# Expert products of a hybrid block stack: gate table spread over the first pass, activations parked in DRAM, two passes instead of one

## The diff under test

The early blocks, their plain matmuls and `hT32` go, and so does the table stage. The alternating loop becomes two passes.

**First pass, all of expert_u.** 128 blocks in two-part form. Blocks 0 to 11 (`EARLY` = 12) come before the transposes, as `mm3` of 256 columns; ahead of block 0 ScalarE makes the first parts of blocks 0 and 1 before it copies out the value banks `Hp`. The other 116 (`BULK`) are as in the old loop. GpSimd makes all second parts, in three slots of `wsplit` (1 to 3). The gelu of each block goes to one of four slots, and SP writes it to DRAM (`acts_parked`, 128 KB a block), except for the last four.

**The table within the first pass.** Group g (four tokens) belongs to block 2 + 112g/64 of the 116. In its turn m VectorE makes the one-hots of the groups of block m + 2: `ones_bank` (second key, in PSUM), `hot_a` (first key), and `hot_b`, the product of `ones_bank` with the gate's two parts side by side (1024 elements). `iota` lies in a PSUM bank too. TensorE does four two-part-ready matmuls of 256 columns ahead of block m, into two of four banks. Each bank holds two tokens, and for each the products with the gate's first and second part. ScalarE copies the low half into the table (two tokens, step 1024 bytes), VectorE adds the high half.

**Second pass, all of expert_v.** 128 blocks, from the last four of the first pass (`KEPT`) on. VectorE makes every second part and weighs; SP loads expert_v and the parked activations, into four slots each.

```diff
-PRELOAD = 48
+PRELOAD = 96
-EARLY, BEFORE = 16, 8
-V_RING = 16
+EARLY = 12
+BULK = NKEYS - EARLY
+KEPT = 4
+TOGETHER = 4
+HOT_GROUPS = S // TOGETHER
+FIRST_HOT, HOT_SPAN = 2, 112
...
+        iota_bank, ones_bank = PS[2][:, 0:NKEYS], PS[3][:, :].rearrange("p (t n) -> p t n", t=TOGETHER)
+        def hot_block(g):
+            return FIRST_HOT + g * HOT_SPAN // HOT_GROUPS
+        def gates_of(g, n):
+            at = TOGETHER * g + 2 * n
+            return gates[:, :, at:at + 2].rearrange("p i t -> p t i")
+        def u_slot(n):
+            return n % 3 + 1
...
+            for n in range(RAW, NKEYS):
+                sp.wait_ge(u_lo, n - 2 if n >= RAW + 3 else u_slot(n) + 1)
+                sp.dma_start(raw0[:, u_slot(n), :], expert_u[n]).then_inc(landed[u_slot(n)], 16)
+                for done in range(3) if n == RAW else [n - 6]:
+                    park_a(done)
...
+                sp.wait_ge(v_lo, e - 3)
+                load_v(e, s, v_block(e))
+                sp.wait_ge(a_mul, e - 3)
+                load_a(s, v_block(e))
...
+            def gate_products(g):
+                pe.wait_ge(hot_made, g + 1)
+                if g >= 2:
+                    pe.wait_ge(hot_out, 2 * (g - 1))
+                for j in range(TOGETHER):
+                    half = slice(j % 2 * 2 * NKEYS, (j % 2 + 1) * 2 * NKEYS)
+                    ins = mm(hot_banks(g)[j // 2][:, half], hot_a[:, g % 2, j, :],
+                             hot_b[:, g % 2, j, :, :].rearrange("p b n -> p (b n)"), True, True)
+                ins.then_inc(hot_full, 1)
...
+            for m in range(BULK):
+                for g in hot_groups_at(m):
+                    gate_products(g)
+                times_u(m)
+            pe.wait_ge(hot_out, 2 * HOT_GROUPS)
+            for e in range(4):
+                times_v(e, e, start=e == 0)
+            with pe.Fori(1, NKEYS // 4 - 1) as i:
+                for s in range(4):
+                    times_v(i * 4 + s, s)
...
+            for n in range(NKEYS):
+                pool.wait_ge(e_hi, n + 1)
+                pool.tensor_tensor(wsplit[:, u_slot(n), 1, :], u_raw(n), f32(wsplit[:, u_slot(n), 0, :]), ALU.subtract).then_inc(u_lo, 1)
...
+            for n in range(2):
+                first_part_of_u(n)
             for t in range(T):
                 for h in range(2):
                     wait_wide_done(act, "xv0", t, h)
                     act.activation(Hp[:, t, h * 512:(h + 1) * 512], PS[2 * t + h][:, :], ACT.Copy).then_inc(wide_out, 1)
...
+            for m in range(BULK):
+                for g in hot_groups_at(m):
+                    act.wait_ge(hot_full, g + 1)
+                    for half, b in enumerate(hot_banks(g)):
+                        act.activation(gates_of(g, half), hot_halves(b)[:, :, 1, :], ACT.Copy).then_inc(hot_lo, 1)
+                wait_a_slot(n)
+                act.wait_ge(a_full, m + 1)
+                act.activation(a, PS[m % 2][:, S:2 * S], ACT.Copy).then_inc(a_lo, 1)
+                if n + 3 < NKEYS:
+                    first_part_of_u(n + 3)
+                else:
+                    first_part_of_v(n + 3 - NKEYS)
+                act.wait_ge(a_sum, m + 1)
+                act.activation(a, a, ACT.Gelu_apprx_tanh).then_inc(a_gelu, 1)
...
+            def make_hots(g):
+                tokens = slice(TOGETHER * g, TOGETHER * (g + 1))
+                all_keys = iota_bank.unsqueeze(1).to_broadcast([P, TOGETHER, NKEYS])
+                key = lambda row: eT[:, row, tokens].unsqueeze(2).to_broadcast([P, TOGETHER, NKEYS])
+                dve.tensor_tensor(ones_bank, all_keys, key(1), ALU.is_equal).then_inc(ones_made, 1)
+                if g >= 2:
+                    dve.wait_ge(hot_full, g - 1)
+                dve.tensor_tensor(hot_a[:, g % 2, :, :], all_keys, key(0), ALU.is_equal)
+                dve.wait_ge(ones_made, g + 1)
+                dve.tensor_tensor(hot_b[:, g % 2, :, :, :], ones_bank.unsqueeze(2).to_broadcast([P, TOGETHER, 2, NKEYS]),
+                                  eT[:, 2:4, tokens].rearrange("p b t -> p t b").unsqueeze(3).to_broadcast([P, TOGETHER, 2, NKEYS]),
+                                  ALU.mult).then_inc(hot_made, 1)
+            def gates_out(g):
+                for n, b in enumerate(hot_banks(g)):
+                    dve.wait_ge(hot_lo, 2 * g + n + 1)
+                    dve.tensor_tensor(gates_of(g, n), hot_halves(b)[:, :, 0, :], gates_of(g, n), ALU.add).then_inc(hot_out, 1)
+            for m in range(BULK):
+                for g in hot_groups_at(m):
+                    gates_out(g)
+                add_halves(m)
+                for g in hot_groups_at(m + FIRST_HOT):
+                    make_hots(g)
...
```

More of the change, by code:

```diff
@@ L751, in _ @@
             load_turns(CHOICE + RAW, FIRST2)
[L753 to L760 removed]
+            for n in range(RAW):
+                sp.wait_ge(*lo_made(FIRST2 - RAW + n))
+                sp.dma_start(sb_raw(n), expert_u[n]).then_inc(first_landed[n], 16)
             for t in range(T):
@@ new lines, in times_v @@
+            def times_v(e, s, start=False, stop=False):
+                pe.wait_ge(v_lo, e + 1)
+                pe.wait_ge(a_w, e + 1)
+                for t in range(T):
+                    for h in range(2):
+                        ins = mm3(PS[4 + 2 * t + h][:, :], lambda a: wexp[:, s % 2, a, tok(t)],
+                                  lambda b: wsplit[:, s, b, h * 512:(h + 1) * 512], start, stop, skip_group_check=True)
+                        if stop:
+                            ins.then_inc(wide_done, 1)
@@ L1546, in _ @@
+            with pe.Fori(1, NKEYS // 4 - 1) as i:
+                for s in range(4):
+                    times_v(i * 4 + s, s)
+            for e in range(NKEYS - 4, NKEYS):
+                times_v(e, e % 4, stop=e == NKEYS - 1)
             pe.wait_ge(in_memT, 64)
@@ L2096, in _ @@
+            for e in range(3, 8):
+                first_part_of_v(e)
+            before = v_landed(8)[1] - 2 * 16
+            assert all(v_landed(e)[1] == 16 * (e // 4) + (before if e % 4 == 0 else v_landed(e % 4)[1]) for e in range(8, NKEYS))
+            with act.Fori(2, NKEYS // 4) as i:
+                for s in range(4):
+                    act.wait_ge(a_v, i * 4 + (s - 3))
+                    first_part(s, (landed[s], i * 16 + v_landed(s)[1]), raw0[:, s, :])
             limit[0] = len(UNITS)
-            split_to(FIRST2 + 1)
@@ new lines, in weigh @@
+            def weigh(e, s, b, turn=0):
+                if isinstance(e, int) and e < KEPT:
+                    a = w = a_slots[e]
+                    dve.wait_ge(a_gelu, BULK - KEPT + e + 1)
+                else:
+                    a, w = a_rows[s], act_e[:, s % 2, :]
+                    dve.wait_ge(a_landed[s], turn)
+                g = gates[:, bass.ds(b, 1), :] if not isinstance(b, int) else gates[:, b:b + 1, :]
+                dve.tensor_tensor(w.unsqueeze(1), a.unsqueeze(1), g, ALU.mult).then_inc(a_mul, 1)
+                if not isinstance(e, int) or e >= 2:
+                    dve.wait_ge(a_v, e - 1)
@@ new lines, in _ @@
+            second_part(2, 2)
+            for e in range(2, 8):
+                weigh(e, e % 4, v_block(e), 16 * (e // 4))
+                second_part((e + 1) % 4, e + 1)
+            with dve.Fori(2, NKEYS // 4 - 1) as i:
+                for s in range(4):
+                    weigh(i * 4 + s, s, i * 4 + (s - KEPT), i * 16)
+                    second_part((s + 1) % 4, i * 4 + (s + 1))
+            for e in range(NKEYS - 4, NKEYS):
+                weigh(e, e % 4, v_block(e), 16 * (e // 4))
+                if e + 1 < NKEYS:
+                    second_part((e + 1) % 4, e + 1)
```

484 lines of the change are left out of this document (162 added, 322 removed).

## The computation

```python
q = (ht @ w_q).reshape(T, 8, 256)
s1 = einsum('thd,nd->thn', q[..., :128], sub_k1); s2 = ... q[..., 128:], sub_k2
v1, i1 = top_k(s1, 16); v2, i2 = top_k(s2, 16)
cand = v1[..., :, None] + v2[..., None, :]; vals, pos = top_k(cand, 16)
experts = (i1 * 128 + i2) at pos; gates = softmax(vals)
a = einsum('cd,chkd->chk', x, expert_u[experts])
out = einsum('chk,chkd->cd', gelu(a) * gates, expert_v[experts])
```

## Where the time went without the edit

| | us |
|---|---|
| median of 3 runs | 1742.88 (1742.87 to 1743.2) |
| profiled execution, from first to last instruction (span) | 1740.9 |
| TensorE busy | 1729.7 (99%) |
| VectorE, ScalarE, GpSimd busy | 1197.6, 997.0, 469.7 |
| early blocks and table, by the first matmuls | 318.8 to 434.7 |
| 112 u blocks and 128 v blocks | 434.7 to 1098.7 |
| TensorE's granted clock | 1.00 throughout |

### Profiler output for the unedited kernel

How to read it: one execution, slowest core, us unless ns; L and a number is a source line. 1 busy time by engine, 2 the same in 40 slices (tenths; PEclk the granted TensorE clock), 3 DMA queues, 4 the chain that set the end, 5 groups by cost and what they waited for, 6 DMA issues and landing times.

```text
span 1740.9 us, 30193 instructions
## 1 busy us (share of the span) xinstructions
PE 1729.7 (99%) x10568; PEld 1525.5 (88%) x10568; DVE 1197.6 (69%) x2467; ACT 997.0 (57%) x1680; POOL 469.7 (27%) x233
## 2 busy tenths in 40 slices
PE   9999999999999999999999999999999999999998
PEld 8997999899788888888888888877899988989997
DVE  6758759899755555555555555876779965769974
ACT  6568664398355555555555555666566645556654
POOL 1120177198044444444444444000000000000000
PEclk9999999999999999999999999999999999999999
DMA  8561555411565555565556665644455564535562
GB/s 309 201 230 45 189 187 187 155 37 58 199 203 192 188 189 191 193 192 188 189 191 240 238 211 190 242 164 146 165 193 194 194 204 147 182 129 186 194 205 74
DMA packets 84717, 313.67 MB, mean 180 GB/s; under 512 B 9360, under 2 KB 9488, under 8 KB 83216
## 3 DMA queue, kind: packets, MB, share of 16 engines
q1 hardware_dynamic: 82768, 304.18, 52.3%
q10 hardware_dynamic: 1856, 8.23, 1.3%
HBM read 304.78 MB, written 7.60 MB: 179 GB/s over the span
## 4 chain that ended last, share of the span: by engine, by line
PE 95%; ACT 2%; DVE 1%; issue 1%; DMA 0%; POOL 0%; ACTq 0%; DVEq 0%; POOLq 0%
PE bank L862 90%; PE bank L1486 3%; PE bank L1266 1%; DVE wsplit L2198 0%; ACT probs L1864 0%; ACT wsplit L1712 0%; DMA X<-x 0%; PE bank L917 0%; PE bank L1128 0%; PE bank L929 0%; DMA raw<-expert_u 0%; PE bank L1079 0%; POOL wsplit L1681 0%; ACT H L1746 0%; ACT HT L1770 0%
## 5 line engine op out<-in xcount | busy, mean ns | idle before, releaser
L862 PE MATMUL bank<-HT,wsplit 128*128 128x256 f32 (+1 forms) x4940 | 713.8, 303 | 1.0 <-DVE wsplit L2198 0.4
L862 PEld LDWEIGHTS bank<-HT,wsplit 128*128 128x128 f32 x4940 | 665.0, 189 | 54.1 <-issue 4.5
L1681 POOL TENSOR_TENSOR wsplit<-raw,wsplit 128x1024 fp32r<-128x1024 f32 x111 | 277.2, 2497 | 381.7 <-ACT wsplit L2061 381.7
L862 PE MATMUL bank<-wsplit,wexp 128*128 128x512 f32 x1536 | 371.0, 392 | 0.3 <-DVE wexp L2795 0.3
L2061 ACT ACTIVATE wsplit<-raw 128x1024 fp32r<-128x1024 f32 x238 | 240.2, 1053 | 181.8 <-PE bank L862 176.6
L862 PEld LDWEIGHTS bank<-wsplit,wexp 128*128 128x128 f32 x1536 | 280.2, 188 | 56.6 <-DVE wsplit L2770 2.5
L2770 DVE TENSOR_TENSOR wsplit<-raw,wsplit 128x1024 fp32r<-128x1024 f32 x127 | 156.5, 1233 | 108.5 <-ACT wsplit L2061 107.8
L1712 ACT ACTIVATE wsplit<-raw 128x1024 fp32r<-128x1024 f32 x146 | 154.3, 1059 | 97.1 <-PE bank L862 96.0
L2198 DVE TENSOR_TENSOR wsplit<-raw,wsplit 128x1024 fp32r<-128x1024 f32 x124 | 151.5, 1234 | 68.7 <-ACT wsplit L1712 67.5
L2198 DVE TENSOR_TENSOR wsplit<-raw1b,wsplit 128x1024 fp32r<-128x1024 f32 x101 | 121.4, 1220 | 39.8 <-ACT wsplit L1712 39.4
L1712 ACT ACTIVATE wsplit<-raw1b 128x1024 fp32r<-128x1024 f32 x102 | 107.4, 1059 | 67.7 <-PE bank L862 63.4
(11 more groups left out here) (324 smaller groups left out, 2050.3 us busy)
## 6 DMA issues: line engine op xcount, KB each, us to landing
raw<-weights SPq DMA_DIRECT2D x148, 512.0 KB, 4.2
raw<-expert_v SPq DMA_DIRECT2D x127, 512.0 KB, 3.4
raw<-expert_u SPq DMA_DIRECT2D x119, 512.0 KB, 3.6
raw1b<-weights SPq DMA_DIRECT2D x102, 512.0 KB, 4.2
raw1a<-weights SPq DMA_DIRECT2D x48, 512.0 KB, 4.4
early_u<-expert_u SPq DMA_DIRECT2D x5, 512.0 KB, 3.5
raw1a<-expert_u SPq DMA_DIRECT2D x4, 512.0 KB, 4.5
parked<-memT SPq DMA_DIRECT2D x1, 2048.0 KB, 7.3
```

What stands on the lines that cost most here:

```text
L862: ins = pe.matmul(out, lhsT, rhs, start=start, stop=stop, **kw)
L1681: pool.tensor_tensor(wsplit[:, s, 1, :], raw0[:, s, :], f32(wsplit[:, s, 0, :]), ALU.subtract).then_inc(u_lo, 1)
```

## Timing with the edit

Slower: a run takes 0.99% more time than it did.

The changed kernel takes 1760.17 us (median of 4 runs, 1759.79 to 1760.59), against 1742.88 before: ratio 1.0099, interval 1.0085 to 1.0114. It is 1% slower, and the forecast of 1758.0 is 2.2 us away. The profiled execution spans 1758.8 us, against 1740.9.

The account below looks back on a forecast made before the run. TensorE, busy 1729.7 of 1740.9 us, was taken as the bound, with GpSimd pacing the table stage. 41 us less work, outweighed by waits at selection and pair, made 15.4 us more: 1756.3 execution, forecast 1758, range 1726 to 1786.

Parts of the forecast that it names:

- Part 1: TensorE's work through the experts: 739 us against 780, so 41 us less if nothing waits.
- Part 2: The start: ScalarE makes a first part before copying the value banks, so memory's transposes wait; cost 2.1 us.
- Part 3: Selection: VectorE's two-operand operations and GpSimd's second parts take turns; it ends at 367.5, TensorE waits about 6 us.
- Part 4: Table in the u pass: VectorE's one-hot pair comes at +3.20 us, TensorE waits 0.87 us 48 times, 42 us.
- rival (a): Table stage: VectorE is ahead, TensorE never waits for a pair, but the selection is hindered; 1716 us, chance 0.10.
- Part 5: Table additions on ScalarE and VectorE fall while VectorE awaits the next block's end: nothing, at most up to 25 us.
- rival (d): Strided additions make VectorE the table stage's bound, or TensorE starves a few tenths a block; 1768 to 1795, chance 0.18.
- Part 6: The v stage, 128 blocks: VectorE's 2.3 us a block fits under 2.74, so nothing; bound 12 us.
- Part 7: Transfers, with parking adding 128 KB to each 512: nothing, and 10 us at most.
- The sum: First full block ends 371.4, u pass 392 us to 763, v stage 351 to 1114; execution 15.4 us longer.
- Rival (b): Table as forecast but selection not hindered by GpSimd: 11 us earlier, 1747 us, chance 0.15.
- Rival (c): Neither the selection's nor the pair's wait occurs, the plan as drawn: 1705 us, chance 0.05.

Follow-up runs that it names:

- experiment 1: Changed kernel with three gate groups' one-hot pairs made ahead instead of two (FIRST_HOT 3): 1723.18 us, ratio to before 0.9885.
- experiment 7: Kernel of experiment 6 with ScalarE's four activation copies moved ahead of its first part of the second early block: 1703.63 us, ratio to before 0.9775.
- experiment 2: Changed kernel with GpSimd's second parts from the third early block held until the selection is done, ScalarE's exponentials moved ahead: 1764.15 us, ratio to before 1.0121.
- experiment 3: Changed kernel with second parts 2 to 12 made by VectorE between its selection steps instead of GpSimd: 1745.90 us, ratio to before 1.0014.
- experiment 9: Changed kernel with 71 spare matmuls ahead of TensorE's wait for the selection: 1758.82 us, ratio to before 1.0092.
- experiment 4: Changed kernel with only the first half (512 of 1024 elements) of the product into the split weights from the third group on: 1735.67 us, ratio to before 0.9958.
- experiment 5: Changed kernel with each bank's table values written in line instead of one to each 1024-byte row: 1760.44 us, ratio to before 1.0101.
- experiment 6: Changed kernel with experiments 1 and 3 together, part 12 moved behind the selection's last step: 1704.60 us, ratio to before 0.9781.
- experiment 8: Changed kernel with 59 spare matmuls ahead of TensorE's wait for the selection: 1759.50 us, ratio to before 1.0097.

## Looking back

### Why the prediction was right

The forecast of 1758.0 was 2.2 us low, the direction and both main causes were right, and the terms behind it were off by more than the sum, with opposite signs. So the causes were foreseen; that the number is as near as 2.2 us is partly luck.

- Part 1, TensorE's work. Right: the v pass takes 348.1 us (351.1 predicted), and with the pair's wait removed (experiment 1) seven u blocks with four groups take 21.47 (21.4).
- Part 2, the start. The transposes came 1.5 us later, not 2.1 (first early block at 320.30 against 318.84). Moving the copies ahead gave 1.0 us back in experiment 7.
- Part 3, the selection. The mechanism held, its extent was mis-sized. I put only two-operand operations in series with GpSimd and had the selection end at 367.5; it ended at 371.8. Of the thirteen operations held up twelve have a single operand (five casts, six comparisons, one scaling), which I had only as the upper bound, and one is a small two-operand one (L2620, 2518 ns). The large steps, which I put in series too, had no part beside them. The sum came near all the same: it has 29.4 us of parts from 327.2 and then 11 us of VectorE's work, and in the trace the same parts end at 360.08, with GpSimd's own waits between them, and 11.7 us of VectorE's work follow. I also had the early blocks late, at 361. GpSimd kept its 2.4 to 2.5 us but for one part of 3.0, and they were out at 356. The hole was therefore 15.9 us wide, not 6; of the difference only the later end, 4.3 us, costs time. Experiments 2 and 3 show the cause: with GpSimd silent the comparisons take 293 ns and the selection ends 28.3 us earlier.
- The half clock was no step of mine. It added 1.9 us (experiment 9), so the first full block was seen at 377.58 instead of 371.4: 4.3 + 1.9 late.
- Part 4, the pair. Right in place, number and nearly in price: exactly 48 waits, 0.77 us each by experiment 1 against 0.87. The pair is there 3.17 us after the block's end, where I had 3.20. The 0.44 for starting on the signal was taken a little low by my own rows, which give 3.22 - 2.74 = 0.48; the waits speak for less, 0.77 + 2.78 - 3.17 = 0.38. Seven blocks took 23.79 us; 24 were expected. Experiments 1 and 4 show that the wait is the latency of VectorE's chain after its own block's end: rival (a), in which a low load would mean no wait, falls.
- Part 5, the additions. Mis-sized and without consequence: 808 ns and 744 ns on average, against 0.42 to 0.59 and 0.39. They are hidden, as experiment 5 shows, so rival (d) does not happen either. VectorE is busy 295.76 of 389.70 us in the pass.
- Part 6, the v stage: nothing, as said; TensorE is busy 348.06 of 348.10 us. Part 7, transfers: blocks of expert_u land in 3.7 us (3.6 before) beside the parked copies; no wait of TensorE ends on one.
- The sum. First full block +6.2, u pass -1.9 (389.7 for 391.6), v pass -3.0: the first matmul after the experts is 16.7 us later than before instead of 15.4. Behind it 1.2 more, which I had at nothing, and no experiment looked at it.

Rival (b), the selection not hindered, is what experiment 3 builds by other means: it took 1745.9 where I had put 1747. Rival (c), neither wait, is experiment 6: 1704.6 for 1705.

The rule that I weighed, the Trainium skill's page SBUF — State Buffer, section "SBUF: two separate sides", makes a GpSimd operation an exclusive holder of the port that it shares with VectorE, and names VectorE operations in a two-port fast mode beside those with two SBUF inputs. I took up only the second kind. The trace fits the first as well: the comparisons on bf16 do 512 elements in 293 ns when alone, against 689 ns for the two-operand comparison of 512 f32 elements at L2718, and it is these that take up to 2.5 us beside GpSimd. That they run in such a mode is read from their speed alone, and for the casts (388 ns for 256 elements) no run shows it. By the same section of the Trainium skill whoever starts first holds the port, either way round. The trace agrees, most clearly in one place: GpSimd's part of 323.77 began just behind the first of three short VectorE operations (323.74, 323.94 and 324.14, 0.3 to 0.4 us each) and took 3.01 us instead of 2.4. The loss falls on VectorE here because its operations beside the parts are short and GpSimd's are long.

The table stage of the kernel before does not speak against this, as I had it. An operation that is held up counts as busy, as VectorE's do in the hole, so two full engines prove nothing. GpSimd's operation there took 1340 ns for 128 elements, where a part of 1024 takes 2494, and both times that VectorE stood still next it ended 0.50 us behind VectorE's last operation (347.96 behind 347.46, 430.38 behind 429.88). Most of the 1340 ns therefore looks like waiting for VectorE; no run takes it apart.

### What to carry to other kernels

Work that an engine has the time for can still be late: count from the event that starts it to the one that needs it, and if that is longer than one turn of the consumer, make it one turn earlier, as `FIRST_HOT = 3` did for 37 us. Before giving GpSimd two-operand work, look at what VectorE does beside it on the path that sets the end, single-operand operations too, and look at the single durations, not at busy shares or means; parts of 1.2 us put between VectorE's own steps were cheaper than the same parts on GpSimd at 2.4. When a gap opens in front of TensorE, read the clock behind it too.

### What the runs showed of the hardware

- VectorE's single-operand operations of 16-bit output are held up by a GpSimd subtraction until it ends: a cast of 256 elements took 2526 ns on average (388 in experiment 2), a comparison of 512 elements 281 ns or up to 2502 and 1104 on average (293). GpSimd's own 2.4 us grew to 2.5 on average and to 3.0 once. Not every single-operand operation is held up: in the kernel before, the searches over 128 f32 elements at 291.44 to 292.42 took their usual 0.28 to 0.29 us beside the GpSimd part of 291.37 to 293.76.
- In the hole TensorE's last matmul ended at 356.0; the granted clock was 1.00 until 359.0 and 0.50 (1.2 GHz instead of 2.4) from there to 376.1, more than 4 us after work began again at 371.8. In experiment 8 a stand of 2.8 us was followed by 0.50 from about 372.5 to 376, in experiment 3 one of 2.4 us by 0.50 from about 358.8 to 362.2. By their mean clocks some executions of both had no such stretch. With no stand (experiment 9) it stayed at 1.00.
- Writing each value of 256 to its own 1024-byte row costs VectorE 0.39 us and ScalarE 0.36 us over writing them in line (experiment 5).
